# Keys, memory keys and memory values from raw fp32 weights in one pass, in place of rounded parts in three

**Profile.** One profiled execution on the slowest core, in us unless ns is written; L12 is line 12 of the kernel. 1 busy time (PEld: TensorE's weight loads), 2 busy tenths in 40 slices (PEclk: granted clock), 3 DMA queues, 4 the chain that ended last, 5 costly groups with the idle time before them and its releaser, 6 DMA issues.

```text
span 290.2 us, 6349 instructions; the slowest of 8 cores (285.9 to 290.2 us)
## 1 busy us (share of the span) xinstructions
PE 273.1 (94%) x2779; PEld 165.4 (57%) x2779; DVE 167.6 (58%) x229; ACT 98.8 (34%) x158; POOL 37.7 (13%) x68
## 2 busy tenths in 40 slices
PE   8399999999899999999999999999999999967993
PEld 8399987433664456585684865466433344323561
DVE  0586612469544535659458544399699955872313
ACT  2667033885300037730543430640501160400122
POOL 0396003005200050103000000100080000000000
PEclk9779999999999999999999999999999999999997
DMA  5999899999999979996999999759999999999911
GB/s 144 298 331 344 282 298 322 372 325 335 337 339 290 313 219 276 331 344 198 340 234 266 323 349 345 276 155 298 317 316 302 341 332 297 296 327 355 335 70 40
DMA packets 20213, 84.27 MB, mean 290 GB/s; under 512 B 2333, under 2 KB 2341, under 8 KB 17624
## 3 DMA queue, kind: packets, MB, share of 16 engines
q1 hardware_dynamic: 17256, 73.57, 78.9%
q0 software_dynamic: 2848, 10.15, 11.2%
q10 hardware_dynamic: 80, 0.13, 0.1%
HBM read 82.72 MB, written 1.12 MB: 289 GB/s over the span
## 4 chain that ended last, share of the span: by engine, by line
PE 72%; DVE 10%; DMA 9%; ACT 4%; issue 3%; SPq 0%; DVEq 0%; ACTq 0%
PE ps L699 24%; PE ps L687 23%; PE ps L707 13%; PE ps L1046 6%; DMA raw<-in_w_OUT 6%; DMA ra<-in_xt 3%; DVE ra L1252 3%; DVE ra L1312 2%; PE ps L985 1%; PE ps L1031 1%; DVE ra L1331 1%; ACT ra L465 1%; PE ps L962 1%; ACT ra L473 1%; PE ps L1065 1%
## 5 line engine op out<-in xcount | busy, mean ns | idle before, releaser
L699 PE MATMUL ps<-raw,xo 128*32 128x512 f32 (+1 forms) x576 | 70.1, 572 | 0.1
L1219 DVE TENSOR_TENSOR w_lo<-raw,w_hi 128x1024 fp32r<-128x1024 f32 x20 | 24.5, 1233 | 26.6 <-ACT w_hi L433 26.5
L1252 DVE SCALAR_TENSOR_TENSOR ra<-raw,xs,ra 128x1024 f32<-128x1024 f32 x28 | 35.9, 1282 | 1.8
L699 PE MATMUL ps<-raw,turned 128*32 128x256 f32 (+1 forms) x384 | 31.7, 452 | 5.0 <-DMA raw<-in_w_PA 4.7
L707 PE MATMUL ps<-raw,xs 128*32 128x256 f32 (+1 forms) x384 | 28.7, 361 | 0.0
L699 PEld LDWEIGHTS ps<-raw,xo 128*32 128x32 f32 x576 | 16.8, 109 | 20.0 <-issue 14.8
L433 ACT ACTIVATE w_hi<-raw 128x1024 fp32r<-128x1024 f32 x20 | 20.5, 1058 | 19.7 <-DMA raw<-in_w_K 7.7
L707 PEld LDWEIGHTS ps<-raw,xs 128*32 128x32 f32 x384 | 13.1, 110 | 20.0 <-issue 18.4
L699 PEld LDWEIGHTS ps<-raw,turned 128*32 128x32 f32 x384 | 12.0, 110 | 20.7 <-issue 11.4
L687 PE MATMUL ps<-xg_lo,w_hi 128*128 128x258 f32 x64 | 19.3, 302 | 4.6 <-DVE xg_lo L1256 4.6
L1046 PE MATMUL ps<-ra 128*128 128x320 f32 x64 | 18.8, 442 | 0.8 <-DVE ra L1353 0.8
(11 more groups left out here) (283 smaller groups left out, 436.0 us busy)
## 6 DMA issues: line engine op xcount, KB each, us to landing
raw<-in_w_BZ SPq DMA_DIRECT2D x4, 1024.0 KB, 33.6
raw<-in_w_CQ SPq DMA_DIRECT2D x4, 1024.0 KB, 11.8
raw<-in_w_CZ SPq DMA_DIRECT2D x4, 1024.0 KB, 12.2
raw<-in_w_V SPq DMA_DIRECT2D x4, 1024.0 KB, 17.9
raw<-in_w_GB SPq DMA_DIRECT2D x4, 1024.0 KB, 10.6
raw<-in_w_AZ SPq DMA_DIRECT2D x4, 1024.0 KB, 9.0
raw<-in_w_MK SPq DMA_DIRECT2D x4, 1024.0 KB, 9.2
raw<-in_w_MV SPq DMA_DIRECT2D x4, 1024.0 KB, 16.0
```

The lines of the kernel that those rows point to most:

```text
L699: ins = MM(ps[r0:r0 + REP, b, cols], left[half][:, part * REP:(part + 1) * REP], right[half], start=start, stop=stop, skip_group_check=True)
L1219: V.tensor_tensor(w_lo[:, n % UNIT_SLOTS, :], src, f32(w_hi[:, n % UNIT_SLOTS, :]), ALU.subtract).then_inc(lo_done, 1)
L1252: V.scalar_tensor_tensor(out=sums, in0=w, scalar=x, in1=sums, op0=ALU.mult, op1=ALU.add).then_inc(row_summed, 1)
```

**Old kernel.**

| | before |
|---|---|
| time, median of 3 runs | 309.28 us (308.97 to 309.44) |
| span of the profiled execution, slowest core | 290.2 us (cores: 285.9 to 290.2) |
| TensorE busy (matmul) | 273.1 us, 94% |
| VectorE busy | 167.6 us, 58% |
| of it writing `w_lo`, 20 units | 24.5 us |
| ScalarE busy | 98.8 us, 34% |
| of it writing `w_hi`, 20 units | 20.5 us |
| moved by DMA | 84.27 MB, 290 GB/s in the mean |
| mean granted TensorE clock of the cores | 0.983 to 0.993 |

**Reference program.**

```python
h = rmsnorm(x, g_norm[l])
a_u, a_v, a_z, b_q, b_k, b_v, b_gd, b_z, c_q, c_z, gl = split_proj(h, w_in[l])   # h @ w_in
...
glog = jax.nn.log_sigmoid((b_gd @ w_g_up + b_g).astype(f32)) / GATE_NORMALIZER
...
kv = rmsnorm(mem, g_mem) @ w_mem_kv
mk, mv = jnp.split(kv, 2, axis=-1)
...
out_c = cross_attn(c_q, mk, mv) * jax.nn.silu(c_z)
x = x + merge(gl, b_gate[l], (out_a, out_b, out_c), w_branch[l], w_out[l])
```

**Patch.**

`w_hi`, `w_lo` and the split activations are gone. The memory these tiles held goes to `raw`, which has ten slots in place of seven. The matmuls of K, MK, MV, of the low-rank gate's input (`wgd`) and of its second factor (`up`) take the fp32 tiles as they are, one matmul where there were three (two for `wgd`; one for `up`, whose parts were stacked in 96 rows and are 16 rows now). Scaling x by `g_norm` is shared: VectorE does the even tiles and ScalarE the odd ones. The memory is scaled by ScalarE alone.

```diff
-RAW_SLOTS, UNIT_SLOTS, AHEAD = 7, 3, 4
+RAW_SLOTS = 10
...
                     last = 2 * (c - RAW_SLOTS) + 1
-                    if SPLIT[last]:
-                        sp.wait_ge(lo_done, SPLITS[last + 1])
-                    else:
-                        sp.wait_ge(unit_done, last + 1)
+                    sp.wait_ge(unit_done, last + 1)
...
-                A(w_hi[:, n % UNIT_SLOTS, :], src, ACT.Copy).then_inc(hi_done, 1)
...
-            def three(out, w, x, start, stop, weights_move=True):
-
-                ins = None
-                for n, (wp, xp) in enumerate(((w[0], x[1]), (w[1], x[0]), (w[0], x[0]))):
-                    left, right = (xp, wp) if weights_move else (wp, xp)
-                    ins = MM(out, left, right, start=start and n == 0, stop=stop and n == 2, skip_group_check=True)
-                return ins
...
+            def unit_weights(name, n, inner):
+                u = AT[name, n]
+                return raw[:, u // 2 % RAW_SLOTS, n % 2 * UNIT:(n % 2 + 1) * UNIT].rearrange("p (k c) -> p k c", c=inner)
...
                     for i in range(2):
                         for s in range(2):
-                            x = [p[:, k, s * SPAN:(s + 1) * SPAN] for p in (xg_hi, xg_lo)]
-                            ins = three(ps[:, 4 * (n // 2) + 2 * i + s, 0:SPAN], [p[:, kk, i * P:(i + 1) * P] for p in w], x,
-                                        k == 0, k == KT - 1, weights_move=False)
+                            ins = MM(ps[:, 4 * (n // 2) + 2 * i + s, 0:SPAN], w[:, kk, i * P:(i + 1) * P], xg[:, k, s * SPAN:(s + 1) * SPAN],
+                                     start=k == 0, stop=k == KT - 1, skip_group_check=True)
...
-                        pe.wait_ge(sem("mem_lo"), k + 1)
-                    x = [p[:, k, :] for p in (mem_hi, mem_lo)]
+                        pe.wait_ge(sem("mem_scaled"), k + 1)
                     for i in range(2):
-                        ins = three(ps[:, 4 + j % 2, i * MEM:(i + 1) * MEM], [p[:, kk, i * P:(i + 1) * P] for p in w], x,
-                                    k == 0 and i == 0, k == KT - 1, weights_move=False)
+                        ins = MM(ps[:, 4 + j % 2, i * MEM:(i + 1) * MEM], w[:, kk, i * P:(i + 1) * P], memg[:, k, :],
+                                 start=k == 0 and i == 0, stop=k == KT - 1, skip_group_check=True)
...
-                        ins = three(ps[:, 4 + m, :], [p[:, kk, :] for p in w], [p[:, k, m * P:(m + 1) * P] for p in (mem_hi, mem_lo)],
-                                    k == 0, k == KT - 1)
+                        ins = MM(ps[:, 4 + m, :], memg[:, k, m * P:(m + 1) * P], w[:, kk, :], start=k == 0, stop=k == KT - 1,
+                                 skip_group_check=True)
...
                     for s in range(2):
-
-                        for part, x in enumerate((xg_lo, xg_hi)):
-                            ins = MM(ps[0:2 * RANK, 6 + s, 0:SPAN], wgd_parts[:, k, :], x[:, k, s * SPAN:(s + 1) * SPAN],
-                                     start=(k == 0 and part == 0), stop=(k == KT - 1 and part == 1), skip_group_check=True)
+                        ins = MM(ps[0:RANK, 6 + s, 0:SPAN], wgd[:, k, :], xg[:, k, s * SPAN:(s + 1) * SPAN], start=k == 0, stop=k == KT - 1,
+                                 skip_group_check=True)
...
-                    w = up_parts[:, h * P:(h + 1) * P]
-                    MM(ps[:, 4 + h, :], w, gd_parts[:, 0:T], start=True, stop=True).then_inc(sem("z_done"), 1)
+                    w = up[:, h * P:(h + 1) * P]
+                    MM(ps[:, 4 + h, :], w, gd[:, 0:T], start=True, stop=True).then_inc(sem("z_done"), 1)
...
-            def lo(u):
-                if u >= NUNITS or not SPLIT[u]:
-                    return
-                n = SPLITS[u]
-                dve.wait_ge(hi_done, n + 1)
-                src = raw[:, u // 2 % RAW_SLOTS, (u % 2) * UNIT:(u % 2 + 1) * UNIT]
-                V.tensor_tensor(w_lo[:, n % UNIT_SLOTS, :], src, f32(w_hi[:, n % UNIT_SLOTS, :]), ALU.subtract).then_inc(lo_done, 1)
...
-            def x_low(k):
-                dve.wait_ge(sem("x_hi"), k + 1)
-                V.scalar_tensor_tensor(out=xg_lo[:, k, :], in0=xraw[:, k, :], scalar=gn[:, k:k + 1], in1=f32(xg_hi[:, k, :]),
-                                       op0=ALU.mult, op1=ALU.subtract).then_inc(sem("x_lo"), 1)
+            def x_scale(k):
+                dve.wait_ge(sem(f"x_loaded{k // 2}"), 16)
+                V.tensor_scalar(xg[:, k, :], xraw[:, k, :], gn[:, k:k + 1], None, ALU.mult).then_inc(sem("x_even"), 1)
```

More of the change, by code:

```diff
@@ L10 @@
 F32 = mybir.dt.float32
-F32R = mybir.dt.float32r
 AX_X = mybir.AxisListType.X
@@ L157, in bass_rows_step @@
         MIXED = BH * OWN + SK
-        ((mkv,), (xg_hi, xg_lo)) = overlay(
-            [("mkv", [P, 2 * KT * XW], F32)], [("xg_hi", [P, KT, XW], F32R), ("xg_lo", [P, KT, XW], F32R)])
+        mkv = sb("mkv", [P, 2 * KT * XW])
+        xg = piece(mkv, 0, (KT, XW))
         um = piece(mkv, 0, (KT, MIXED))
@@ L171, in bass_rows_step @@
         A_SIZE = KT * XW + 3 * BH * XW + 3 * T + NT * MIXED + T
-        ((ra,), (mem_hi, mem_lo, _)) = overlay(
-            [("ra", [P, A_SIZE], F32)], [("mem_hi", [P, KT, MEM], F32R), ("mem_lo", [P, KT, MEM], F32R),
-                                         ("behind_mem", [P, A_SIZE - 2 * KT * MEM], F32)])
+        ra = sb("ra", [P, A_SIZE])
         A_KT = KT * XW
@@ L180, in bass_rows_step @@
         xr = piece(ra, 0, (NT, D))
+        memg = piece(ra, 0, (KT, MEM))
         kt = piece(ra, A_KT, (BH, XW))
@@ L214, in bass_rows_step @@
         gates = {"GB": gate, "GC": sbz, "GA": gate, "PB": gate, "PC": sbz, "PA": gate}
[L216 to L220, removed]
+        ((turned,), (early,)) = overlay([("turned", [P, 2, WIDE], F32)], [("early", [P, 1672], F32)])
+        up = early[0:RANK, 0:HALF]
+        gd = early[0:RANK, 512:512 + XW]
         ssum = early[:, 1028:1028 + XW]
@@ L223, in bass_rows_step @@
         wgd = piece(early, 1544, (KT, RANK))
-        gd_raw = o_rows[0:2 * RANK, 0:HALF]
+        gd_raw = o_rows[0:RANK, 0:HALF]
         qe = sb("qe", [P, 2 * BH * OWN])
         qd, eq = piece(qe, 0, (BH, OWN)), piece(qe, BH * OWN, (BH, OWN))
[L228 to L231, removed]
+        rr_wide = piece(qe, BH * OWN, (NT, RANK))
+        cqt_pt = sb("cqt_pt", [P, 2 * WIDE])
         cqt, pt = cqt_pt[:, 0:WIDE], cqt_pt[:, WIDE:2 * WIDE]
@@ L285, in bass_rows_step @@
         w_loaded = [sem(f"w_loaded{i}") for i in range(RAW_SLOTS)]
-        hi_done, lo_done, unit_done = sem("hi_done"), sem("lo_done"), sem("unit_done")
+        unit_done = sem("unit_done")
         row_summed, rows_joined = sem("row_summed"), sem("rows_joined")
@@ L350, in _ @@
             pool.dma_start(wgd, wgd_in).then_inc(sem("wgd_loaded"), 16)
-            pool.dma_start(up, up_in).then_inc(sem("up_loaded"), 16)
+            pool.dma_start(up, up_in[0:RANK, :]).then_inc(sem("up_loaded"), 16)
             pool.wait_ge(w_loaded[1], 16)
@@ L423, in link @@
                 act.wait_ge(sem("act_link"), steps[0])
-            def hi(u):
-                if u >= NUNITS or not SPLIT[u]:
-                    return
[L428 to L432, removed]
-                A(w_hi[:, n % UNIT_SLOTS, :], src, ACT.Copy).then_inc(hi_done, 1)
-            def x_high(k):
+            def x_scale(k):
                 act.wait_ge(sem(f"x_loaded{k // 2}"), 16)
-                A(xg_hi[:, k, :], xraw[:, k, :], ACT.Copy, scale=gn[:, k:k + 1]).then_inc(sem("x_hi"), 1)
+                A(xg[:, k, :], xraw[:, k, :], ACT.Copy, scale=gn[:, k:k + 1]).then_inc(sem("x_odd"), 1)
             def keys_out(pair):
@@ L452, in gate_input @@
                 act.wait_ge(sem("gd_done"), 1)
[L453 to L459, removed]
+                A(gd_raw[:, 0:SPAN], ps[0:RANK, 6, 0:SPAN], ACT.Copy).then_inc(sem("gd_raw"), 1)
+                A(gd_raw[:, SPAN:T], ps[0:RANK, 7, 0:T - SPAN], ACT.Copy).then_inc(sem("gd_raw"), 1)
             def decay_abs():
@@ L484, in decay_exps, with memory_scale @@
                 A(zb[:, h, 0:T], gc[:, h, 0:T], ACT.Exp, scale=-DECAY, bias=c447[h]).then_inc(sem("key_decay"), 1)
-            def memory_high(k):
+            def memory_scale(k):
                 act.wait_ge(sem("mem_loaded"), 16)
                 act.wait_ge(sem("u_done"), KT)
-                A(mem_hi[:, k, :], mraw[:, k, :], ACT.Copy, scale=gm[:, k:k + 1]).then_inc(sem("mem_hi"), 1)
+                A(memg[:, k, :], mraw[:, k, :], ACT.Copy, scale=gm[:, k:k + 1]).then_inc(sem("mem_scaled"), 1)
             def rows_out(name, dst, func, n=KT - 1, width=HALF):
@@ L512, in hooks @@
                     keys_out(0)
[L513 to L517, removed]
                 if name == "K" and n == 3:
@@ L524, in hooks @@
                     gate_input()
-                if name == "Q" and n == 2:
-                    gate_input_high()
                 if name == "Q" and n == 3:
@@ L552, in hooks @@
                     if n < 4:
-                        memory_high(2 * n)
```

(101 more changed lines are left out.)

6 lines of the change are left out of this document (removed).

**After the run.** The edit cost 8.3% of the run time.

The changed kernel takes 334.24 us (333.24 to 335.41, 4 runs) against 309.36 us (308.97 to 309.52, 4 runs) on the same chip: 1.0825 times, 95% interval 1.0773 to 1.0877, 24.9 us slower.

A forecast was written before the change was run, and what follows sets the result against it. The prediction took TensorE to bound the kernel nearly everywhere, busy 273.1 of 290.2 us. Some 27.5 us more TensorE time less 10 us given back made 17.5 us, so 309.3 + 17.5 = 327 us, range 319 to 334.

The forecast's parts named there:

- Direction: K, MK, MV: one fp32 pass is dearer than three fp32r passes, 0.470 against 0.372 us at 256 columns.
- The size of a pass: K, MK, MV: priced from the token mixing's 1.84 ns a column; K gains 7.4 us, MK 6.3, MV 7.1.
- the prediction's price of three passes: K, MK, MV before: three fp32r matmuls take 3 x 0.119 us at 258 columns, 0.372 at 256, 0.718 at 512.
- The gate: Low-rank gate: input goes from 3.9 to 7.6 us, second factor from about 1 to about 4 us.
- What is given back: First key matmul about 1 us earlier, waits for low parts perhaps 2 us, 7 us at the end; 10 us in all.
- the slots: PC and PA: ten slots let the queue run ahead; with small gaps hidden under the records' overlap, 7 us taken back.
- The sum: Whole kernel: 27.5 us more TensorE time less 10 us given back, net 17.5 us, added to 309.3 us.
- the clock and the base: Whole kernel: no term for a changed clock; the net 17.5 us was added to the measured 309.3 us.

**Why the prediction missed.**

**Main cause.** With the key block K (the keys of all 512 tokens) in raw fp32 on the full array, TensorE's granted clock falls to 0.81 within K, between 19 and 24 us, on all eight cores of every profile with that block in one pass; the mean clock of each core is 0.88 to 0.91 in all sixteen such executions, where 26 executions with K in fp32r passes never have all eight cores low. With K and the low-rank gate alone in one pass the kernel took 331.2 us at a mean clock of 0.89, against 292 us at 0.98 for the kernel before on the same chip where every core was near 0.98; with the memory's two blocks alone in one pass it took 299 us at 0.986. Between the two profiled spans, 290.2 us at 0.983 and 332.8 us at 0.895, some 30.0 of 42.6 us are clock (an estimate: span times mean clock is 285.3 and 297.9 us). A small part of these, about 3 us, is a stretch of 7 us at half clock within and behind the gate's second factor. The other 12.6 us are the dearer passes, less what the change gives back.

**Direction: right.** It was said that one fp32 pass is dearer than three fp32r passes. In K it is 33.03 us against 25.56 (at a mean clock of 0.84 against 0.90), in the memory's keys (MK) 31.3 against 24.2, and 28.8 at full clock. Four fp32r passes in place of three made the kernel before 310.4 us, 18.9 us more, at an unchanged clock, and K took 33.34 us then. The Trainium skill, page "FP8 and Floating Point Precision", section "TensorE Precision Notes", says that true fp32 takes four passes through the array; by that rule a single pass saves nothing over three, and the trace agrees, with 0.456 us for a matmul of 256 columns in fp32 and 7.87/16 = 0.49 us for four in fp32r.

**The size of a pass: too large at full clock.** The prediction scaled the token mixing's 1.84 ns a column and got 0.470 us at 256 columns and 0.94 at 512; at full clock the kernel after has 0.456 and 0.86 us. A line through these two gives 0.557 us at the mixing's 320 columns, where 0.588 was measured, so the mixing is a little dearer than its columns; why was not looked into. For the memory's two blocks the forecast was 6.3 + 7.1 = 13.4 us more. With these blocks alone in one pass it was 28.8 - 24.2 = 4.6 us for the keys and, with 28.5 us where the prediction's price of three passes gives 23.0, 5.5 us for the values (MV).

**The gate: close in time, and its clock missed.** Expected 7.6 and about 4 us for its input and its second factor; measured 8.78 and 4.63 us. On the profiled core part of the input, about 3 us, and the latter half of the second factor, which uses 16 of the array's 128 rows, ran at half clock, and so did the thin matmuls behind it up to 73 us, which were at full clock before.

**What is given back: right in kind, the slots too high.** The sum took back 10 us, 7 of them near the end by slots that let the queue run ahead. The 4.7 us in which TensorE waited for the weights of PA, a block near the end, are gone; with seven slots 3.3 us of them return, and 0.5 us for the last block, and the kernel took 338.6 us, 4.3 us more than with ten, so the term is nearer 4 than 7. K starts at 10.98 us, 1.45 us earlier than before.

**The step that failed: the clock and the base.** The sum was made of durations at the clock of the profile before, nearly all of it 1.00, and put a change of the clock at nothing without a reason; it was added to 309.3 us as if the 19 us between span and time were a constant outside the span. They are not: an unchanged kernel before took 291.5 us at a span of 289.6 us. The missing term, some 30 us of lower clock, and the base, some 18 us too high for that profile, partly cancelled, and the net work was 12.6 us by the same estimate where the sum had 17.5: 327 - 18 + 30 - 5 = 334 us. So it is luck that 327 us came as near as it did to 334.2 us. On the base that belongs to the profile, 291.5 us, the prediction's own 17.5 us would have given 309 us.

**What holds for the measured 24.9 us.** The 24.9 us are the 42.7 us between 291.5 and 334.2 us, less what the 309.4 us of before already lose, some 18 us. In the experiments executions of that kernel were at 311.3 to 315.7 us when two cores of one die were at 0.88 to 0.89, and it is likely that the 309.4 us are such; the clocks of those four executions were not recorded, so this is argued and not shown.

**Left open.** What in K lowers the clock is not settled. The format matters: with four fp32r passes, and K as long as in the changed kernel, the mean clock of each core stayed at 0.98 to 0.99. The amount matters little: with a quarter of K's matmuls left out, K took 25.99 us and the mean clock was still 0.88. But the memory's blocks, in the same format on the full array and alone in one pass, ran at 1.00, as does the fp32 token mixing of the kernel before. The place at the start of the kernel, and the data, were not varied, and what ScalarE and VectorE do during K changed with the format. Nor is it known what ends the low clock: three variants with K in one pass have 0.81, but for short stretches at half clock, up to 182 to 184 us and 1.00 from there on, while the profile of the changed kernel, from another measurement, has 0.81 in 8 to 12 pieces on each core, up to about 310 us. In sum it is much the same, 149 to 155 us a core there and 121 to 154 us here. How much of the later pieces K accounts for is not shown.

**What to carry to other kernels.**

Fewer passes are not less time when a pass is in fp32: price it near four passes of the rounded format, and split operands in three where the other engines have room for it. Before a duration is carried from a profile to a time, compare the span with the time of the same execution and read the granted clock of each core; a gap of 19 us in 309 was not an overhead, as 1.8 and 1.9 us lay outside the span where both were known. Where TensorE sets the end, a change of number format can be paid for in stages that it does not touch, so the clock by slices belongs in the comparison.

**What the runs showed of the hardware.**

The granted clock has a level of 0.81 beside the half clock of the start. The Trainium skill, page "TensorE: Matmul & The Clock Gate", section "Seeing it yourself", describes it: a peak-current limiter that takes a die to 13/16 of 2.4 GHz once three of its cores run dense matmuls, within some 5 to 20 us, for as long as the load lasts, and depending on the data. The level agrees (0.81), and so does the delay: in the run with K and the gate alone in one pass K began at 10.45 us, and the clock was full from 16 us and 0.81 from 23 us. The rest differs here, and the measurement decides. Eight cores with TensorE 94 to 95% busy ran at 0.98 to 0.99 in the kernel before and with four rounded passes. The low clock ended at 184 us with TensorE as busy as ahead of it. And in the kernel before it took only two cores of a die in five of the eight executions with lowered cores, while the other two kept 0.98; the two were always neighbours, 0 and 1 or 2 and 3, and in the profile of the changed kernel the two of such a pair fall to 0.81 within 0.3 us of each other, each counted from its own first instruction.

One fp32 matmul leaves two records and takes about as long as four fp32r ones of its size (0.456 against 0.49 us at 256 columns). At 0.81 the mixing's eight records take 2.85 us in place of 2.35. In one execution of the kernel before all four cores of a die had a mean clock of 0.81 (331 us of span, beside 288 us on the other die).

A busy TensorE can be at half clock: behind eight records of fp32 matmuls over 16 of the 128 rows it was granted 0.51 for 7 us in the changed kernel and 0.52 for 10 us with K and the gate alone in one pass, its records without a gap, where the kernel before had 1.00.
